# Three 256-column matmuls in place of a 512 and a 256 in the experts' first products

**Profiler page.** One profiled execution on the slowest core, in us unless ns is written; L12 is line 12 of the kernel. 1 busy time (PEld: TensorE's weight loads), 2 busy tenths in 40 slices (PEclk: granted clock), 3 DMA queues, 4 the chain that ended last, 5 costly groups with the idle time before them and its releaser, 6 DMA issues. The chain is left out here.

```text
span 4218.2 us, 64084 instructions
## 1 busy us (share of the span) xinstructions
PE 4082.8 (97%) x26722; PEld 3637.4 (86%) x26722; DVE 2903.3 (69%) x4657; ACT 1978.5 (47%) x3149; POOL 9.6 (0%) x20
## 2 busy tenths in 40 slices
PE   8999988999999999999998999999999999999998
PEld 8999977999997897687777999988888888888887
DVE  8898654667867774456676555698766766667666
ACT  5444474444453243365553434236555555555554
POOL 0000000000000000000000000000000000000000
PEclk9999999999999999999999999999999999999999
DMA  8888543368755442210002554447555454554552
GB/s 319 324 312 322 206 142 120 121 230 299 280 180 208 181 171 99 83 61 1 1 1 90 170 211 150 171 150 291 207 221 203 177 231 186 200 219 175 222 202 100
DMA packets 135870, 763.29 MB, mean 181 GB/s; under 512 B 12320, under 2 KB 28832, under 8 KB 66208
## 3 DMA queue, kind: packets, MB, share of 16 engines
q1 hardware_dynamic: 135584, 759.21, 49.2%
HBM read 736.09 MB, written 23.07 MB: 180 GB/s over the span
## 5 line engine op out<-in xcount | busy, mean ns | idle before, releaser
L3594 PE MATMUL ps<-pieces,gact_parts 128*128 128x512 f32 x3072 | 701.8, 389 | 0.2 <-DVE gact_parts L3709 0.2
L3594 PEld LDWEIGHTS ps<-pieces,gact_parts 128*128 128x128 f32 x3072 | 574.6, 188 | 120.1 <-DVE gact_parts L3709 0.6
L3567 PE MATMUL ps<-hp_parts,pieces 128*128 128x512 f32 x1664 | 588.9, 399 | 0.0
L881 PE MATMUL ps<-x_rounded,ring_rounded 128*128 128x256 f32 x1952 | 548.0, 281 | 0.0
L3688 DVE TENSOR_TENSOR pieces<-ring,pieces 128x512 fp32r<-128x512 f32 x464 | 320.7, 691 | 263.2 <-ACT pieces L3636 262.1
L3569 PE MATMUL ps<-hp_parts,pieces 128*128 128x256 f32 x1664 | 467.2, 281 | 0.0
L3636 ACT ACTIVATE pieces<-ring 128x512 fp32r<-128x512 f32 x464 | 293.4, 632 | 351.8 <-PE ps L3569 243.4
L3636 ACT ACTIVATE pieces<-area 128x512 fp32r<-128x512 f32 x460 | 289.8, 630 | 273.2 <-PE ps L3594 190.5
L3688 DVE TENSOR_TENSOR pieces<-area,pieces 128x512 fp32r<-128x512 f32 x460 | 317.0, 689 | 134.7 <-ACT pieces L3636 126.2
L3567 PEld LDWEIGHTS ps<-hp_parts,pieces 128*128 128x128 f32 x1664 | 312.7, 188 | 77.7
L881 PEld LDWEIGHTS ps<-x_rounded,ring_rounded 128*128 128x128 f32 x1952 | 368.9, 189 | 0.0
(11 more groups left out here) (561 smaller groups left out, 9260.5 us busy)
## 6 DMA issues: line engine op xcount, KB each, us to landing
ring<-u_dram SPq DMA_DIRECT2D x128, 1024.0 KB, 6.1
area<-v_dram SPq DMA_DIRECT2D x115, 1024.0 KB, 9.0
ring<-w_mod_dram SPq DMA_DIRECT2D x96, 1024.0 KB, 7.2
ring<-w_mg_dram SPq DMA_DIRECT2D x80, 1024.0 KB, 4.9
ring<-w_z_dram SPq DMA_DIRECT2D x77, 1024.0 KB, 5.1
ring<-w_branch_dram SPq DMA_DIRECT2D x80, 512.0 KB, 4.1
ring<-w_out_dram SPq DMA_DIRECT2D x32, 1024.0 KB, 5.0
ring<-w_y_dram SPq DMA_DIRECT2D x20, 1024.0 KB, 4.9
```

The lines of the kernel that those rows point to most:

```text
L881: return nc.tensor.matmul(out, rest, hn_rounded[:, k, :], start=False, stop=last)
L3567: both = nc.tensor.matmul(bank(s).rearrange("p (a t) -> p a t", t=T), piece[:, b, 0, k * P:(k + 1) * P], hp2[:, :, c, :], start=(j == 0 an ...
L3594: last = nc.tensor.matmul(out, gact[:, 1 - k, ga, s, t * P:(t + 1) * P], piece[:, b, va, :], start=(s == 0 and w == 0), stop=(s == GROUP - ...
```

**Timings so far.**

- time, median of 3 runs: 4219.27 us (4214.77 to 4220.52)
- the profiled execution: time, span: 4220.02 us, 4218.2 us
- TensorE busy: 97%
- TensorE weight loads: 86%
- VectorE busy: 69%
- ScalarE busy: 47%
- mean granted clock of TensorE: 0.989

**Computes.**

```python
act = jax.nn.gelu(jnp.einsum('td,thkd->thk', hx, u[idx]), approximate=False)
return jnp.einsum('thk,thkd->td', wts * act, v[idx])
```

**Modification.** In the u phase the 512-column matmul becomes two of 256 columns, one for each part of the tokens, and both are summed with the third product in the first half of the bank. The second halves are no longer written. The copy of the second halves and the sum of halves go, with their two semaphores; the Gelu reads the four first halves from PSUM where the copy stood, and the next u phase waits for the Gelu. The weights of the rounded part are the stationary operand of both new matmuls, each with a weight load of its own, as everywhere in this kernel (26722 matmuls, 26722 loads).

```diff
-                        pe.wait_ge(halves_summed, after_early(g))
+                        pe.wait_ge(gelu_made, after_early(g))
                     b = n % NPIECES
                     for k in range(4):
                         c = 4 * QUARTERS[j] + k
-                        both = nc.tensor.matmul(bank(s).rearrange("p (a t) -> p a t", t=T), piece[:, b, 0, k * P:(k + 1) * P], hp2[:, :, c, :],
-                                                start=(j == 0 and k == 0), stop=False)
+                        for part in range(2):
+                            nc.tensor.matmul(bank(s, 0, T), piece[:, b, 0, k * P:(k + 1) * P], hp2[:, part, c, :],
+                                             start=(j == 0 and k == 0 and part == 0), stop=False)
                         last = nc.tensor.matmul(bank(s, 0, T), piece[:, b, 1, k * P:(k + 1) * P], hp2[:, 0, c, :],
                                                 start=False, stop=(j == 3 and k == 3))
...
-        def keep_half(act, g, end):
+        def gelu_act(act, g, end):
             act.wait_ge(pieces_used, end)
             act.wait_ge(gact_split, g)
-            nc.scalar.activation(gel, ps[:, 0:4, T:2 * T], ACT.Copy).then_inc(half_kept, 1)
-
-        def gelu_act(act, g):
-            act.wait_ge(halves_summed, after_early(g) + 1)
-            nc.scalar.activation(gel, gel, ACT.Gelu).then_inc(gelu_made, 1)
+            nc.scalar.activation(gel, ps[:, 0:4, 0:T], ACT.Gelu).then_inc(gelu_made, 1)
...
                     if n == 3 and has_u(g):
-                        keep_half(act, g + 1, v_base(g))
-                    if n == 6 and has_u(g):
-                        gelu_act(act, g + 1)
+                        gelu_act(act, g + 1, v_base(g))
...
-        def sum_halves(dve, g):
-            dve.wait_ge(half_kept, after_early(g) + 1)
-            nc.vector.tensor_tensor(gel, gel, ps[:, 0:4, 0:T], ALU.add).then_inc(halves_summed, 1)
...
-                    if n == 4 and has_u(g):
-                        sum_halves(dve, g + 1)
```

More of the change, by code:

```diff
@@ L738, in build @@
         wexp_landed = [new_sem(f"expert_weights_landed_{k}") for k in range(2)]
-        rounded, remainders, pieces_used, half_kept, halves_summed, gelu_made, weighted, gact_rounded, gact_split, products_added = (new_sem(n) for n in (
-            "pieces_rounded", "piece_remainders", "pieces_used", "half_kept", "halves_summed", "gelu_made", "gelu_weighted", "gact_rounded", "gact_split", "products_added"))
+        rounded, remainders, pieces_used, gelu_made, weighted, gact_rounded, gact_split, products_added = (new_sem(n) for n in (
+            "pieces_rounded", "piece_remainders", "pieces_used", "gelu_made", "gelu_weighted", "gact_rounded", "gact_split", "products_added"))
         st_res = stage("residual", 1, pe=" ".join(f"turned{b}" for b in range(8)), dve=" ".join(f"r{c}" for c in range(DC)))
```

**After the run.** Run time stayed within half a per cent, up by 0.19%.

| | before | after |
|---|---|---|
| time, median | 4220.96 us (4214.36 to 4225.24, 13 runs) | 4228.8 us (4224.54 to 4234.21, 13 runs) |
| ratio after / before, 95% interval | | 1.0019 [1.0011, 1.0028] |
| profiled execution: time, span | 4220.0, 4218.2 us | 4225.1, 4223.3 us |
| a u phase, start to start | 22.60 us, 353.1 ns a step | 23.03 us, 359.9 ns a step |
| a v phase | 21.78 us | 21.79 us |

A forecast was written before the change was run, and what follows sets the result against it. TensorE's own pace, without idle time in the expert loop, was taken as the bound. Dropped work counted 0 and the split +6.5 us, giving 4226.5 against the profiled execution and 4225.8 us against the median, range 4216 to 4233.

The forecast's parts named there:

- The work dropped is worth nothing: Expert loop: dropping 26 VectorE sums and 26 ScalarE copies was worth 0, lying beside a TensorE without idle time.
- The freed busy time: Whole kernel: VectorE's busy time should fall by 31.5 us and ScalarE's by 26 to 27, without trace in the end.
- no instruction limit: TensorE's queue: 3328 more instructions, their fetching hidden as in the z stage, worth 0.
- The one term of the sum: u phase: three 256-column matmuls a step at 357.0 ns in place of 353.1, over 1664 steps, +6.5 us.
- the point of failure: u phase: the prediction is wrong if a step takes under 348.0 or over 358.2 ns.
- rival 2: u phase: steps go at the query product's pace, 6.9 ns more each, +11.5 us, 4230.8 us, slower; chance 0.30.
- the query product: L982 to L984: three 256s streaming the changed lines' moving operand, 360.0 ns a step, the upper bound.
- The class "same": Whole kernel: time within about 0.2%, 8.4 us, which can't be told from no change; chance 0.61.
- y: Earlier stage with one product in both forms: 357.1 ns for three 256s, 232.6 ns per 512, source of the 357.0.
- Rival 3: u phase: the 512's two runs were the expensive part; 340.4 ns a step, -21.1 us, 4198.2 us, faster; chance 0.07.
- Rival 4: u phase: the added weight load is not hidden, 188 ns x 1664 = 313 us, 4532 us; chance 0.02.
- the rule that the prediction took from it: Matmul start to start: column count over 2.4 GHz plus about 2.5 ns; for 1664 extra matmuls an estimated +4.2 us.

The follow-up runs named there:

- the evacuation alone: Kernel before with its old matmuls, but the Gelu reads PSUM, with no copy and no sum of halves: 4221.25 us against 4221.12, ratio 1.0002.

**Why the prediction was right, and where not.**

**The work dropped is worth nothing: right, and shown.** The run with the evacuation alone has the time of the kernel before. Cover was there as said: no idle time on TensorE, Gelu 20 us ahead of its deadline, 1.008 us from PSUM where 1.01 was taken.

**The freed busy time** was forecast at 31.5 us on VectorE and 26 to 27 on ScalarE; it was 26.2 and 22.2. The groups' lengths overlap with their neighbours' at the ends (in ScalarE's timeline after, the rounding begun at 3350.15 lasts 0.63, and the Gelu starts at 3350.69), and busy time counts such an overlap once. In the traces, 27.3 of the 31.5 us of the sums have no other VectorE instruction beside them; of copy and Gelu it is 43.3 of 53.4 us before, of the one Gelu 21.1 of 26.2 after, 22.2 less. So the overlap accounts for ScalarE's difference and for most of VectorE's. It moved nothing.

**The v phase unchanged, no idle time, no instruction limit: right.** 21.79 us, 0.0 us before the changed groups.

**The one term of the sum was too small.** "I take 357.0, from the stage that has the same product in both forms: 3.9 ns x 1664 = +6.5 us." The step is 359.9 ns, 6.8 ns more than the 353.1 before, +11.2 us. That is over the 358.2 named as the point of failure: it was rival 2's case, not the forecast's, the pace of the query product to the tenth of a nanosecond. Rival 2's 4230.8 us is 2.0 from the median, the forecast's 4225.8 is 3.0, so the medians alone don't tell them apart; the u phase does (forecast 22.85, rival 2 23.04, measured 23.03). The class "same" came from a term that lies on its border, and that it held is in part luck: the loop's own +11.2 us would be 0.27%, past the 8.4 us at which the prediction drew the line, and only the 3.5 us that the medians don't show keep the time inside.

The failed choice was what makes a stage "near". I ranked y first because it holds one product in both forms, and counted against the query product that its weights come from another tile. But form was not what sets the pace: identical instructions ran from 340.4 to 359.9 ns when tiles were moved by 64 bytes, and the query product itself went from 360.0 to 350.0. The query product streams the very tile of the changed lines from the very place, and at this placement it had the answer. But with the tile moved the two part, by up to 9.6 ns (340.4 against 350.0 at 64 bytes, 356.0 against 360.0 at 96), so its agreement to a tenth was luck as well; its weights lie elsewhere. No stage of the kernel before could have told the paces of the other placements: all its long stretches of three 256s run at 352 to 360 ns a step, and the changed lines, by placement, at 340 to 360. What these rows could bear was the range of 353.3 to 360.0 ns, not the 357.0.

**Rival 3** was wrong in its reason (two runs cost nothing) and yet its pace, 340.4, exists: three 256s reach it when the tiles lie 64 bytes apart from where they are. **Rival 4** is out, since a load still lies under each matmul; the run with four 128s shows where it begins to count.

**What to carry to other kernels.**

When TensorE is without idle time, work taken from the other engines is worth nothing, and the price of a split is read from the starts in the timeline, not from columns or lengths. The pace of a matmul of 256 columns with its own load hung here on where its operands lie. No one stage tells it, not even one that streams the same tile, so keep the whole spread of the stages as the range, with room below it. Before such an edit is dropped as slower, run it with its tiles some tens of bytes apart: here, of five new placements, one turned +0.19% into -0.33% (with seven of its 11 executions quick), one gave the time of the kernel before, and three were slower still.

**What the runs showed of the hardware that was not expected.**

- Identical matmuls at a granted clock of 1.00 go at 113.5 to 120.0 ns for 256 columns and 226.9 to 233.3 ns for 512, when nothing is changed but where the moving operand lies against the weights (moved together by 96 bytes: no change). That looks as if streaming and loading get in each other's way. The Trainium skill, "SBUF — State Buffer", section "Who interferes with whom", gives TensorE two independent read ports, one for the moving operand and one for the loads, and says that "PE and ACT never wait on anyone". These runs are hard to square with that for this pattern; whether the two streams wait for each other, and for what, they don't show.
- A load of 128 columns followed another every 112.9 ns on average where the 512 was cut into four, whatever its shown length of 190 ns. The Trainium skill, "TensorE: Matmul & The Clock Gate", section "LDWEIGHTS (loading the stationary operand)", gives columns over 1.2 GHz, 106.7 ns as an estimate for 128, which is near. The section "Back-to-back issue gap" of the same page of the Trainium skill calls the rule that the prediction took from it that of a matmul by itself, and says that in a stream with loads the spacing is set by the load and the matmul together, but its measured 81 ns for 128 columns is well under these 112.9.
- One execution holds two steady paces of the same lines (21.77 and 22.61 us in turn). Why is open.
